# Expert row fetches interleaved between two tables, and attention units issued in pairs

## The diff under test

In the experts the eight passes become one sequence of 512 slots. For each slot GpSimd issues the gather from U and then the gather from V, into a ring of 12 slots with two rows each. GpSimd reads the index straight from the table of choices, without a copy into a small buffer and the small addition that followed it; it waits for the consumer of each ring slot and not for half a ring. Loops with registers are unrolled. VectorE takes the dot products of a group of four slots, does a piece of the choice for the next tile, and then weighs the group's four coefficients; ScalarE applies gelu to each group and builds four diagonals; TensorE multiplies all V rows, and VectorE adds none of them. Small copies (`let_through`) ahead of each step of the choice go. In attention the helper works on pairs of units: the two products for scores of a pair are issued one behind the other, each pair's transposed probabilities leave PSUM in one copy, and there are four score buffers for three. In differential attention the two softmaxes of one head, whose operands lie on partitions 0 to 63 and 64 to 127, become neighbours; in dilated attention neighbouring heads lie so already.

Where a whole block is new, only its new text is shown.

```diff
--- before.py
+++ after.py
...
-PASSES = tuple((kind, t) for t in range(TT) for kind in "uv")
-TURNS = SLOTS // RING
-HALF = RING // 2
-ADDED = (3, 7, 11, 15)
-MULTIPLIED = tuple(s for s in range(RING) if s not in ADDED)
+ROWS = 12
+GROUP = 4
+DIAGS = 8
+ADDED = None
+
+
...
-        ring = sb("row_ring", [P, RING, D])
-        now = sb("idx_now", [P, RING], U32)
-        dots = sb("dots_now", [P, RING])
-        dot = sb("dots", [P, TT, SLOTS])
-        coef = sb("coef", [P, TT, SLOTS])
-        diag = sb("diag", [P, RING, P])
-        zero = sb("zero", [P, P])
+        ring = sb("row_ring", [P, ROWS, 2, D])
+        dots = sb("dots", [P, NS])
+        coef = sb("coef", [P, NS])
+        diag = sb("diag", [P, DIAGS, P])
...
                 def _(pool):
-                    def turn(n, i, first=False):
-                        kind, t = PASSES[n]
-                        for half in range(2):
-                            lo = half * HALF
-                            if not first:
-                                for used, per in users[kind]:
-                                    pool.wait_ge(used, i * per + (t * TURNS * per - per + (half + 1) * per // 2))
-                            if n:
-                                for used, per in users["v" if kind == "u" else "u"]:
-                                    turns = TURNS * (t if kind == "u" else t + 1)
-                                    pool.wait_ge(used, turns * per - per + (half + 1) * per // 2)
-                            if n == 0 and half == 0 and not first:
-                                pool.wait_ge(picked, 1)
-                            if n and kind == "u" and half == 0:
-                                pool.wait_ge(picked, i + (t * PH - PH + 2))
-                            pool.tensor_copy(now[:, lo:lo + HALF], idx[:, t, bass.ds(i * RING + lo, HALF)]) \
-                                .then_inc(idx_ready, 1)
-
-                            pool.wait_ge(idx_ready, i * 4 + (n * TURNS * 4 + half * 2 + 1))
-                            pool.tensor_tensor(gatekeeper[:], now[:, lo:lo + 1], now[:, lo:lo + 1],
-                                               ALU.add).then_inc(idx_ready, 1)
-                            for s in range(lo, lo + HALF):
-                                pool.indirect_dma_start(
-                                    ring[:, s, :], None, A["peer_u"] if kind == "u" else A["peer_v"],
-                                    bass.IndirectOffsetOnAxis(ap=now[:, s:s + 1], axis=0)).then_inc(row[s], 16)
-
-                    for n, (kind, t) in enumerate(PASSES):
-                        if t == 0:
-                            turn(n, 0, first=True)
-                            with pool.Fori(1, TURNS) as i:
-                                turn(n, i)
-                        else:
-                            with pool.Fori(0, TURNS) as i:
-                                turn(n, i)
+                    for n in range(NS):
+                        t, s, r = n // SLOTS, n % SLOTS, n % ROWS
+                        if s % TOPK == 0 and (t or s // TOPK == PH - 1):
+                            pool.wait_ge(picked, t * PH + s // TOPK - (PH - 2))
+                        at = bass.IndirectOffsetOnAxis(ap=idx[:, t, s:s + 1], axis=0)
+                        if n >= ROWS:
+                            pool.wait_ge(dotted, n - ROWS + 1)
+                        pool.indirect_dma_start(ring[:, r, 0, :], None, A["peer_u"], at).then_inc(u_row[r], 16)
+                        if n >= ROWS:
+                            if (n - ROWS) % GROUP == ADDED:
+                                pool.wait_ge(v_added, added_before(n - ROWS) + 1)
+                            else:
+                                pool.wait_ge(v_multiplied, multiplied_before(n - ROWS) + 1)
+                        pool.indirect_dma_start(ring[:, r, 1, :], None, A["peer_v"], at).then_inc(v_row[r], 16)
 
...
+                    for G in range(NS // GROUP):
+                        t, part = G * GROUP // SLOTS, G % (SLOTS // GROUP)
+                        if part == 0:
+                            gates(t)
+                        for n in range(G * GROUP, (G + 1) * GROUP):
+                            dot(n)
+                        h, piece = divmod(part, TOPK // GROUP)
+                        if t + 1 < TT:
+                            if piece == 0:
+                                choice.sides(done, t + 1, h)
+                            elif piece == 1:
+                                choice.pairs(done)
+                            elif piece == 2:
+                                choice.names(done, t + 1, h, picked)
+                        if t and part == 4:
                             take(t - 1)
+                        if t and part == 8:
+                            mean(t - 1)
+                        if t and part == 12:
+                            norm(t - 1)
+                        weigh(G)
+                        if ADDED is not None:
+                            dve.wait_ge(coef_ready, G + 1)
+                            add_row(G * GROUP + ADDED)
...
+                        act.wait_ge(dotted, at.stop)
+                        act.activation(coef[:, at], dots[:, at], ACT.Gelu).then_inc(gelu_done, 1)
+                        act.wait_ge(coef_ready, G + 1)
+                        for n in range(at.start, at.stop):
+                            if n % GROUP == ADDED:
+                                continue
+                            m = multiplied_before(n)
+                            if m >= DIAGS:
+                                act.wait_ge(v_multiplied, m - DIAGS + 1)
+                            act.activation(diag[:, m % DIAGS, :], chip.ident[:], ACT.Copy,
...
+                        pe.wait_ge(v_row[r], 16 * (n // ROWS + 1))
+                        pe.wait_ge(diag_ready, m + 1)
                         for b2 in range(2):
+                            last = pe.matmul(chip.ps[:, 2 * t + b2, :], diag[:, m % DIAGS, :],
+                                             ring[:, r, 1, b2 * 512:(b2 + 1) * 512], start=s == 0, stop=ends)
+                        last.then_inc(v_multiplied, 1)
...
+    PAIRS = N // 2
+    score_bank = (0, 1, 2, 5)
     with ExitStack() as ctx:
         sb = lambda name, shape: ctx.enter_context(buffer(nc, name, shape, F32))
+        neg = sb("neg_logits", [P, 4, S])
+        prob = sb("probs", [P, 4, S])
+        probT = sb("probsT", [P, 2, 2, S])
         with stage(nc, "scored", "masked", "exped", "turned", "turned_out", "weighted", "kept") as \
                 (scored, masked, exped, turned, turned_out, weighted, kept):
+            def logits(n):
+                return chip.ps[:, score_bank[n % 4], 0:units[n].width]
+
             with nc.Block() as block:
                 @block.tensor
                 def _(pe):
+                    def score(p):
+                        if p >= 2:
+                            pe.wait_ge(masked, 2 * (p - 1))
+                        for n in (2 * p, 2 * p + 1):
+                            pe.matmul(logits(n), units[n].q, units[n].k, start=True, stop=True).then_inc(scored, 1)
+
+                    def turn(p):
+                        if p:
+                            pe.wait_ge(turned_out, p)
+                        for e in range(2):
+                            n = 2 * p + e
+                            pe.wait_ge(exped, n + 1)
+                            for j in range(units[n].width // P):
+                                last = pe.transpose(chip.ps[:, 3 + e, j * P:(j + 1) * P],
+                                                    prob[:, n % 4, j * P:(j + 1) * P], chip.ident[:])
+                        last.then_inc(turned, 1)
+
+                    def weigh(p):
+                        pe.wait_ge(turned_out, p + 1)
+                        for e in range(2):
+                            n = 2 * p + e
+                            if n % G == 0 and n >= 2 * G:
+                                pe.wait_ge(kept, n // G - 1)
+                            vs = units[n].values
                             for j, v in enumerate(vs):
+                                last = pe.matmul(chip.ps[:, 6 + n // G % 2, n % G * width:(n % G + 1) * width],
+                                                 probT[:, p % 2, e, j * P:(j + 1) * P], v, start=j == 0,
                                                  stop=j == len(vs) - 1)
                             last.then_inc(weighted, 1)
 
+                    for p in range(PAIRS + 2):
+                        if p < PAIRS:
+                            score(p)
+                        if p >= 2:
+                            weigh(p - 2)
+                        if 1 <= p <= PAIRS:
+                            turn(p - 1)
+
                 @block.vector
                 def _(dve):
+                    for p in range(PAIRS + 1):
+                        if p < PAIRS:
+                            for n in (2 * p, 2 * p + 1):
```

(128 more changed lines are left out.)

133 lines of the change are left out of this document (32 added, 101 removed).

## What the kernel has to compute

```python
sc, pos = lax.top_k(cand, PEER_TOPK)
idx = jnp.take_along_axis(cidx, pos, axis=-1)
gate = jax.nn.softmax(sc, axis=-1)
ug = jnp.take(u_tab, idx, axis=0)
act = jax.nn.gelu(jnp.einsum('td,thkd->thk', xb, ug).astype(jnp.float32), approximate=False)
vg = jnp.take(v_tab, idx, axis=0)
return jnp.einsum('thk,thkd->td', (gate * act).astype(xb.dtype), vg)
```

```python
s = jnp.einsum('bhqd,bhkd->bhqk', qb, kf).astype(jnp.float32) * scale + bias
p = jax.nn.softmax(jnp.where(causal, s, -jnp.inf), axis=-1)
o = jnp.einsum('bhqk,bhkd->bhqd', p.astype(v.dtype), v)
```

## Baseline

| | before |
|---|---|
| median of three runs | 3927.98 us |
| profiled execution, its own time | 3941.99 us |
| profiled execution, span | 3940.3 us |
| TensorE busy | 2667.3 us (68%) |
| VectorE busy | 2106.8 us (53%) |
| ScalarE busy | 903.5 us (23%) |
| GpSimd busy | 1457.5 us (37%) |
| share of the span that the gathers' packets took of 16 DMA engines | 37.5% |
| TensorE, mean granted clock | 0.812 |

### Profiler output for the unedited kernel

One profiled execution on the slowest core, in us unless ns is written; L12 is line 12 of the kernel. 1 busy time (PEld: TensorE's weight loads), 2 busy tenths in 40 slices (PEclk: granted clock), 3 DMA queues, 4 the chain that ended last, 5 costly groups with the idle time before them and its releaser, 6 DMA issues. The chain is left out here.

```text
span 3940.3 us, 47276 instructions
## 1 busy us (share of the span) xinstructions
PE 2667.3 (68%) x17008; PEld 1920.5 (49%) x17008; DVE 2106.8 (53%) x4150; ACT 903.5 (23%) x1558; POOL 1457.5 (37%) x1417
## 2 busy tenths in 40 slices
PE   7789869005930593049403977977999799659998
PEld 6479858002310231013101446556887687547876
DVE  4644446776677667766765232544553313554543
ACT  3333222001200120012001222423332312433322
POOL 0333003688788878887888730000000000000000
PEclk9889979557965796569756988868999897569999
DMA  3220021789998999899989952002222221012222
GB/s 120 84 69 20 14 96 60 251 308 337 371 333 315 340 371 325 300 322 376 343 296 336 381 204 71 1 16 90 97 96 74 66 79 35 25 54 96 96 77 88
DMA packets 188286, 692.80 MB, mean 176 GB/s; under 512 B 21168, under 2 KB 21424, under 8 KB 182256
## 3 DMA queue, kind: packets, MB, share of 16 engines
q0 software_dynamic: 147456, 536.94, 37.5%
q1 hardware_dynamic: 40688, 153.85, 11.5%
HBM read 681.24 MB, written 9.47 MB: 175 GB/s over the span
## 5 line engine op out<-in xcount | busy, mean ns | idle before, releaser
L1688 PE MATMUL ps<-row_ring,diag 128*128 128x512 f32 x1536 | 690.5, 605 | 900.2 <-ACT diag L1647 877.5
L1688 PEld LDWEIGHTS ps<-row_ring,diag 128*128 128x128 f32 x1536 | 286.4, 192 | 1305.1 <-ACT diag L1647 901.9
L1523 DVE CUSTOM_DVE_ANT_0 row_ring<-row_ring,h 128x1024 f32<-128x1024 f32 x512 | 627.0, 1227 | 228.5 <-DMA row_ring<-in_peer_u_dram,idx_now 217.9
L1502 POOL DMA_INDIRECT row_ring<-in_peer_u_dram,idx_now x512 | 635.6, 1241 | 146.1 <-issue 137.0
L1190 POOL TENSOR_TENSOR x_res<-x_res,post_normed 128x1024 f32<-128x1024 f32 x8 | 18.6, 2347 | 1612.4 <-DVE post_normed L1177 1612.4
L1502 POOL DMA_INDIRECT row_ring<-in_peer_v_dram,idx_now x512 | 532.9, 1041 | 145.8 <-issue 136.8
L1534 DVE SCALAR_TENSOR_TENSOR x_res<-row_ring,coef,x_res 128x1024 f32<-128x1024 f32 x128 | 165.0, 1289 | 316.8 <-DMA row_ring<-in_peer_v_dram,idx_now 316.8
L164 PE MATMUL ps<-h_parts,up_parts 128*128 128x512 f32 x704 | 276.3, 392 | 14.6 <-DVE up_parts L176 14.6
L165 PE MATMUL ps<-h_parts,up_parts 128*128 128x512 f32 x704 | 275.8, 392 | 0.0
L166 PE MATMUL ps<-h_parts,up_parts 128*128 128x512 f32 x704 | 275.7, 392 | 0.0
L1647 ACT ACTIVATE diag<-ident,coef 128x128 f32<-128x128 f32 x384 | 149.4, 400 | 486.8 <-PE ps L1688 481.6
(11 more groups left out here) (456 smaller groups left out, 5116.9 us busy)
## 6 DMA issues: line engine op xcount, KB each, us to landing
up_ring<-in_ffn_w_up_dram SPq DMA_DIRECT2D x44, 1024.0 KB, 4.9
row_ring<-in_ffn_w_down_dram SPq DMA_DIRECT2D x44, 512.0 KB, 3.5
w_ring<-in_w_in_dram SPq DMA_DIRECT2D x20, 512.0 KB, 3.5
w_ring<-in_peer_wq_dram SPq DMA_DIRECT2D x16, 512.0 KB, 3.5
row_ring<-in_peer_u_dram,idx_now POOLq DMA_INDIRECT x512, 6.0
row_ring<-in_peer_v_dram,idx_now POOLq DMA_INDIRECT x512, 6.2
w_ring<-in_od_w_qk_dram SPq DMA_DIRECT2D x16, 512.0 KB, 3.6
fed<-rwkv_scratch SPq DMA_DIRECT2D x8, 768.0 KB, 5.0
```

What stands on the lines that cost most here:

```text
L1502: pool.indirect_dma_start(ring[:, s, :], None, A["peer_u"] if kind == "u" else A["peer_v"], bass.IndirectOffsetOnAxis(ap=now[:, s:s + 1], ...
L1523: dve.tensor_tensor_reduce(ring[:, s, :], ring[:, s, :], h2[:, t, :], 1.0, 0.0, ALU.mult, ALU.add, dots[:, s:s + 1]).then_inc(u_used, 1)
L1688: last = pe.matmul(chip.ps[:, bank + b2, :], diag[:, s, :], ring[:, s, b2 * 512:(b2 + 1) * 512], start=False, stop=False, skip_group_check ...
```

## Forecast, written ahead of the run

The prediction took GpSimd's back-to-back issue of gathers to bound the experts. From 3928 us it took 105 us for the experts and 35 us for attention, giving 3788 us, between 3710 and 3870.

## Measured

Run time went down by 5.9%.

| | before | after |
|---|---|---|
| median | 3927.47 us (3922.90 to 3945.14, 4 runs) | 3701.84 us (3690.39 to 3707.26, 4 runs) |
| profiled execution, span | 3940.3 us | 3688.7 us |
| first gather's start to last gather's end | 705.6 to 2302.7: 1597 us | 701.9 to 2099.6: 1398 us |
| latent and differential attention, first to last exp | 2493.3 to 2627.5: 134 us | 2295.6 to 2390.6: 95 us |
| of it differential, first score product to last output copy | 2544.7 to 2631.9: 87 us | 2349.6 to 2399.9: 50 us |

The change makes the kernel faster: the ratio is 0.9414, 95% interval 0.9376 to 0.9451, or 226 us by the medians.

The account below looks back on a forecast made before the run.

Parts of the forecast that it names:

- What bounds the experts: Experts: GpSimd's back-to-back issue of gathers sets the end; neither TensorE nor VectorE becomes the limit.
- The copy and the addition, put at 0.12 us a gather: Experts, GpSimd: each gather's share of the index copy and small addition, 0.12 us, is taken away.
- The gather instruction, put at a mean of 1.13 us: Experts, GpSimd: 1.24 or 1.04 us before, slow beside unbroken dot products; these now take about half the time, so 1.13 us.
- The additions of V rows: Experts: VectorE loses its additions, TensorE gets a third more rows; neither becomes the limit.
- The floor of 1.39 us a gather from the DMA engines' share: Experts: 367 GB/s at a share of 0.97 leaves 1.39 us a gather at a share of 1.0.
- The gap between gathers, put at 0.28 us: Experts, GpSimd: a gap of 0.28 us, added to the instruction, gives 1.41 us a gather.
- the feared slower side: Experts: waits for every gather and unrolled code cost GpSimd 0.15 us more each; kernel 4,020 us; chance of slower 0.06.
- The length of the stage before: Experts: the 1,024 gathers took 1,572 us before the change.
- The sum: Experts: gathers go from 1,572 to about 1,450 us, called 110 us less, some 5 lost to first and last slots.
- Attention, put at 35 us: Attention: overlapping score products and perhaps a higher clock save 20 us in differential, 15 us in dilated; latent gains nothing.

## Looking back

### Why the kernel got faster, and why by more than predicted

The forecast was 3788 us, between 3710 and 3870; the kernel takes 3701.84 us, 226 us under before, and lies below that range.

The main cause is the time that GpSimd needs to issue the 1,024 gathers of expert rows. The stream of gathers fell from 1597 to 1398 us, 199 of the 252 us between the two profiled executions. Of it 127 us are an index copy and a small addition for every eight gathers, and 83 us are gathers that wait less for VectorE (1169 to 1086 us in the instruction); gaps took some 10 us back. Taking the copy and the addition out of the kernel before, with GpSimd's loop unrolled and nothing else changed, brought 112 us (3924.17 to 3812.22 us). Putting them back into the kernel after cost 119 us (3821.19 us), and putting VectorE's additions of V rows back cost 120 us (3821.73 us).

Point by point:

- **What bounds the experts.** The prediction said that GpSimd's own issue of gathers is the limit. The four runs on the experts bear this out: the kernel moved each time with GpSimd's time.
- **The copy and the addition, put at 0.12 us a gather.** This term was sound in size. What it is made of was not seen: with both put back into the kernel after, they took 60 us themselves, and the gathers took 82 us more.
- **The gather instruction, put at a mean of 1.13 us.** This step missed. I took the slowing as proportional to the share of time in which VectorE runs dot products. It depends on when a gather begins: inside a 1024-column operation it waits for the rest of it (1.75 us for one begun 0.29 us into a dot product), ahead of one it runs beside it at 0.94 us. After the change 170 of the 1,024 gathers begin about 1.0 us into a dot product, where they lose about 0.1 us; before it 26 did. That GpSimd, the landing of a U row and its dot product fall into step because each U row is followed by a V row is my reading of this, and no run tested it. The mean came to 1.06 us; 0.07 us on 1,024 gathers is 72 us. The Trainium skill, "SBUF — State Buffer", section "Who interferes with whom", says that issue order and not the shape of an operation decides who is blocked. For gathers the trace agrees; for VectorE it does not, as 449 dot products that began while a gather ran took the usual 1.22 us.
- **The additions of V rows.** The prediction counted them as VectorE's load only, and VectorE was not the limit. In truth they held gathers: 117 met one and lost 49 us before. Put back, they held gathers for 77 us directly, and the dot products held them for 42 us more.
- **Interleaving.** Interleaving U with V was not a gain by itself. With the direct index and the additions still on VectorE, the stream took 1451 us in eight passes and 1516 us in one interleaved sequence; giving the additions to TensorE brought it to 1398 us.
- **The floor of 1.39 us a gather from the DMA engines' share.** This was wrong: the mean gather came to 1.365 us. The last token tile ran at 409 GB/s at a share of 1.03, which is 1.28 us a gather, and with dot products over 256 columns the whole stage did, in 1312 us and a kernel of 3620.67 us (one run). A share of 0.97 had been read as nearly full, when the engines could still move 11% more than the 367 GB/s shown with it.
- **The gap between gathers, put at 0.28 us.** It became 0.30 us. The waits for each slot did no more than that, and unrolled code did not hold GpSimd up, so the feared slower side did not come.
- **The length of the stage before.** I took 1572 us, from about 730 us on; the gathers ran for 1597 us, from 705.6 us on.
- **The sum.** The prediction took the gathers from 1,572 to about 1,450 us and called that 110 us less; it is 122 us.
- **Attention, put at 35 us.** The direction was right, the sizes too small: 37 us in differential attention, where 20 were forecast, and 19 us in dilated attention, where 15 were. Score products on opposite halves of the rows overlap: in dilated attention, at a granted clock of 0.50 before and after, they kept TensorE busy 43.2 us and then 22.1 us. The transposes fell there too, from 25.2 to 18.0 us, and no run told the two apart. In differential attention, with the old order of units alone put back, the stage took 63 us in place of 50; so the order is a third of its gain. The rest came with pairs and with a clock at 1.00 in most of the stage, where it had been 0.50 for 70 of 87 us. These two were not told apart.

Added up: the forecast had 105 us in the experts and 35 in attention, 140 in all; the traces show 199 and 58 us, less 5 us elsewhere. The 94 us that were missing in the experts are 52 us of stream after the change (1398 for 1,450 us), 25 us of its length before, 12 us of the sum, and 5 us kept back for the first and last slots.

### What to carry to other kernels

Where GpSimd issues many gathers back to back, count its instruction time first, and look at single gathers beside VectorE's timeline: a mean of 1.24 us was made of 0.94 us and waits of up to 1.1 us for a 1024-column operation with two inputs. Taking long VectorE operations away from such a stage, or giving them to another engine, paid here though VectorE idled more than a third of the time (542 of 1398 us after the change). Small operations between gathers cost more than their own duration here, 60 us of them lengthened the stream by 131 us, as gathers then began earlier in VectorE's operations. Interleaving two streams of gathers is not a gain by itself: it made the stream 65 us longer while the additions stayed. A share of DMA time near 1.0 is not proof of a full memory path; look whether some stretch of the same trace moves more bytes.

### What the hardware showed that was not expected

- A gather instruction on GpSimd takes 0.935 us when free. Begun inside a VectorE operation of two inputs and 1024 columns it ends about 0.8 us after that operation does; begun 0.17 us ahead of one it takes 0.94 us. The dot product is not held by a gather: 449 that began while one ran took 1.22 us as always. GpSimd's small operations are held too: the small addition took 0.19 us when free and 1.19 us when begun about 0.1 us into a VectorE operation on a whole row, 533 ns in the mean before and 221 ns when put into the kernel after.
- Gathers of 4 KB rows moved 409 GB/s for a whole stage of 1312 us, at a profiled share of 1.03, with dot products cut to 256 columns.
- 128 additions of 1.29 us, 165 us of work for which VectorE had 542 us of idle time, cost 120 us of kernel time.
- TensorE, busy without pause, was granted 0.50 of its clock for 70 us of differential attention before, and reached 1.00 less than 10 us into it after the change, about 20 us into it with pairs and the old order of units; dilated attention stayed at 0.50 in both.
